# A rotary key with its weights loaded, column sums of pre-added squares, and an out projection without a meeting ahead of it

### What is the reference?

```python
def mixer_a(xn, w_in, conv_w, q_norm, w_q_up, kv_norm, w_kv_up, w_out):
    proj = xn @ w_in
    g_b, g_c, hv, c_q, c_kv, k_r = jnp.split(proj, [o1, o2, o3, o4, o5], axis=-1)  # c_q 768, c_kv 256, k_r 32 columns
    y_conv = g_b * short_conv(g_c * hv, conv_w)
    q = (rms_norm(c_q, q_norm) @ w_q_up).reshape(b, s, MLA_HEADS, MLA_NOPE + MLA_ROPE)
    ...
    kv = (rms_norm(c_kv, kv_norm) @ w_kv_up).reshape(b, s, MLA_HEADS, MLA_NOPE + MLA_V)
    k_rope = jnp.broadcast_to(rope(k_r[:, :, None, :], pos), (b, s, MLA_HEADS, MLA_ROPE))
    ...

def mixer_c(xn, w_in, pe_k, w1_k, w2_k, pe_v, w1_v, w2_v, w_out):
    ...
        return (g_blk[:, :, 0, :, :, None] * o_cmp + g_blk[:, :, 1, :, :, None] * o_slc
                + g_blk[:, :, 2, :, :, None] * o_win)
    ...
    return out @ w_out
```

### What does the change do?

The rotary key is computed transposed: its weights, split into KRH and KRL, are loaded, and the activations' high and low parts are streamed; ScalarE copies the result to KRT, and four transposes bring it back to rows. VectorE adds the six squared tiles of the query latent into one and the two of the key latent into one, so that eight products with ONES are left. Transposes and sums stand after the fourth product of the query projection. In the third mixer the four engines no longer meet after the last pair. The out projection has weight buffers of its own (CWH, CWL); VectorE subtracts part 0 ahead of the last pair's weights and part 1 before its gathering, and TensorE does the last spreads after part 0. ScalarE waits for the last gathering ahead of part 2.

```diff
@@ -366,6 +366,7 @@
     GBT, GCT, HVT, CQ, CKV = big(0, 4, T), big(2048, 4, T), big(4096, 4, T), big(6144, 6, T), big(9216, 2, T)
     YC, QM, KN, KM = GBT, big(2048, MLA_H, T), big(6144, NT, MLA_H, QK_D), big(12288, MLA_H, T)
     KRN, KR2, RT = big(10240, NT, 32), big(10368, NT, 32), big(10496, 3, 512)
+    KRT = BIG[0:32, 11520:12032]
     OT2, LSQ = big(6144, 4, T), NAT[:, :, :].rearrange("p a (c b) -> p (a c) b", c=2)
     QN = NAT[:, :, :].rearrange("p a b -> p (a b)")[:, 0:NT * 768].rearrange("p (a b) -> p a b", a=NT)
     KVN = HT[:, :, :].rearrange("p (a c) b -> p a (c b)", c=2)
@@ -424,6 +425,8 @@
 
         return nc.alloc_sbuf_tensor_at(name, shape, dt, offset=start)
 
+    KRH, KRL = (over(n_, big_at + (10496 + 256 * i) * F, [P, ND, 32], F32R) for i, n_ in enumerate(("KRH", "KRL")))
+
     Q2 = over("Q2", big_at, [P, ND, T])
     NKA = over("NKA", big_at + 4096 * F, [P, 2 * NSA_G, T], F32R)
     NKB = over("NKB", big_at + 8192 * F, [P, 2 * NSA_G, T], F32R)
@@ -460,6 +463,7 @@
     WT, CIH = over("WT", wh_at, [P, 2, T], F32R), over("CIH", wh_at + 1408 * F, [P, T], F32R)
     MX = over("MX", wh_at + 1024 * F, [P, NSA_H, NT, 6])
     FMX = over("FMX", big_at + 14880 * F, [P, NH1, NT, 4])
+    CWH, CWL = (over(n_, big_at + 2048 * i * F, [P, 2, 2, W], F32R) for i, n_ in enumerate(("CWH", "CWL")))
     RST, SUMS = over("RST", wl_at, [P, 3, T]), over("SUMS", wl_at + 1536 * F, [P, T])
     GS_, G = over("GSIG", ones_at, [48, T]), over("G", sw_at, [P, T])
     KCA, KCB = KCH, KCL
@@ -749,6 +753,11 @@
 
         BUFFERS = {"down0": (NHH, NHL), "down1": (NHH, NHL)}
 
+        def weight_buffers(stage):
+
+            return (CWH, CWL) if stage == "cout" else (WH, WL)
+
+
         def input_buffers(stage):
 
             return BUFFERS[stage] if stage in BUFFERS else (HTH, HTL)
@@ -897,7 +906,7 @@
 
                 if SPLIT[stage] + q > 1:
                     act.wait_ge(part_begun, part_no(stage, q, turn, parts_a_turn))
-                ins = nc.scalar.copy(WH[:, q % 2], halves_of(n, q))
+                ins = nc.scalar.copy(weight_buffers(stage)[0][:, q % 2], halves_of(n, q))
                 if stage in INPUTS:
                     if stage in BUFFERS:
                         m = GR["up" + stage[-1]] + q % 16 // 2
@@ -1206,12 +1215,15 @@
                     ins = nc.scalar.activation(LSQ[:, 4 * m + b, :], PB[4 - 4 * m + b][:, :], ACT.Square)
                 ins.then_inc(l_sq, 1)
 
+            nc.scalar.copy(KRH[:, :, :], SW[:, :, SW_KR:SW_KR + 32]).then_inc(narrow_high, 1)
             latent_squares(0)
             upto(20)
             latent_squares(1)
+            act.wait_ge(acc_done, g + 6)
+            nc.scalar.copy(KRT, PB[4][0:32, :]).then_inc(l_sq, 1)
             act.wait_ge(l_ms, 1)
             nc.scalar.activation(LRMS, LSUM, ACT.Sqrt).then_inc(l_rms, 1)
-            act.wait_ge(l_c, 2)
+            act.wait_ge(l_c, 3)
 
             evac(GR["qup"], lambda b: QN[:, b, 0:W], scale=lambda b: LRSTD[:, b:b + 1])
 
@@ -1348,8 +1360,11 @@
                         move_out(h, b)
                 if n < len(NSA_BLOCKS) and n % PER_HEAD == PER_HEAD - 1 and n // PER_HEAD + 2 < NSA_H:
                     max_row(n // PER_HEAD + 2)
-            meet(act, "act")
+            act.wait_ge(q_ready, NSA_H)
+            act.wait_ge(c_used, 13)
             upto = splitter(split, "cout", chunk_list("cout", 4))
+            upto(2)
+            act.wait_ge(c_used, 3 * NSA_H // 2 + 1)
             upto(6)
             half_squares("cout")
             upto(8)
@@ -1531,7 +1546,6 @@
                 high = NQA[0:DH, h % 4, :] if h % 2 == 0 else NQB[DH:P, h % 4, :]
                 nc.gpsimd.tensor_tensor(NQB[0:DH, h % 4, :], src, high.bitcast(F32), ALU.subtract).then_inc(q_ready, 1)
                 pool.wait_ge(q_ready, h + 1)
-            meet(pool, "pool")
 
 
         @blk.tensor
@@ -1581,14 +1595,14 @@
                         lhs, rhs = xp[:, kk, cols_of_b], wp[:, k, :]
                     yield pe.matmul(dst, lhs, rhs, start=(start and n == 0), stop=(stop_ and n == 2))
 
-            def split_group(g, stage, q0, kind, parts=4, wait_norm=None, midway=None, by_bank=False):
+            def split_group(g, stage, q0, kind, parts=4, wait_norm=None, midway=None, midway_at=2, by_bank=False):
 
                 await_set(g)
                 x = input_buffers(stage)
                 for m in range(parts):
                     q = q0 + m
                     pe.wait_ge(low_ready, part_no(stage, q) + 1)
-                    w = (WH[:, q % 2], WL[:, q % 2])
+                    w = tuple(t[:, q % 2] for t in weight_buffers(stage))
                     for b in range(4):
                         for k in range(2):
                             kk = 2 * (q % 2) + k if kind == "D" else 2 * m + k
@@ -1604,7 +1618,7 @@
                                     begin(ins, None)
                         if by_bank and m == parts - 1 and b < NT - 1:
                             ins.then_inc(bank_done, 1)
-                    if midway is not None and m == 2:
+                    if midway is not None and m == midway_at:
                         midway()
                 ins.then_inc(acc_done, 1)
 
@@ -2066,20 +2080,25 @@
                 split_group(GR["ain"] + m, "ain", 4 * m, "T", wait_norm=NORM_LOW["ain"] if m == 0 else None)
             g = GR["ain"] + 5
             await_set(g)
-            for i in range(NT):
-                for k in range(ND):
-                    for n, x in enumerate((HTH, HTL)):
-                        ins = pe.matmul(PB[4][:, i * 32:(i + 1) * 32], x[:, k, i * P:(i + 1) * P].bitcast(F32),
-                                        SW[:, k, SW_KR:SW_KR + 32], start=(k == 0 and n == 0), stop=(k == ND - 1 and n == 1))
+            pe.wait_ge(narrow_low, 2)
+            for k in range(ND):
+                for n, (w, x) in enumerate(((KRH, HTH), (KRH, HTL), (KRL, HTH))):
+                    ins = pe.matmul(PB[4][0:32, :], w[:, k, :], x[:, k, :], start=(k == 0 and n == 0),
+                                    stop=(k == ND - 1 and n == 2))
             ins.then_inc(acc_done, 1)
 
-            pe.wait_ge(l_sq, 2)
-            for i in range(NT):
-                for at_, tiles in ((i, range(6)), (NT + i, (6, 7))):
-                    for k in tiles:
-                        ins = pe.matmul(PB[5][:, 2 * at_:2 * at_ + 2], LSQ[:, k, i * P:(i + 1) * P], ONES[:, 0:2],
-                                        start=(k == tiles[0]), stop=(k == tiles[-1]))
-            ins.then_inc(l_sum, 1)
+            def rotary_keys_T_and_sums():
+
+                pe.wait_ge(l_sq, 3)
+                for i in range(NT):
+                    pe.transpose(PB[5][:, i * 32:(i + 1) * 32], KRT[:, i * P:(i + 1) * P], IDENT[0:32, 0:32])
+                pe.wait_ge(l_c, 2)
+                for m in range(2):
+                    for i in range(NT):
+                        at_ = 2 * (m * NT + i)
+                        ins = pe.matmul(PB[6][:, at_:at_ + 2], LSQ[:, 6 * m, i * P:(i + 1) * P], ONES[:, 0:2],
+                                        start=True, stop=True)
+                ins.then_inc(l_sum, 1)
 
             g, c = GR["qup"], CH["qup"]
             await_set(g)
@@ -2093,6 +2112,8 @@
                                         start=(m == 0 and k == 0), stop=(m == 1 and k == kk - 1))
                         if b == 0 and k == 0:
                             begin(ins, c + m)
+                    if m == 0 and b == 0:
+                        rotary_keys_T_and_sums()
             ins.then_inc(acc_done, 1)
             await_set(g + 1)
             await_chunk(c + 2)
@@ -2156,7 +2177,7 @@
             for m in range(2):
                 split_group(g + m, "cin", 4 * m, "T", wait_norm=NORM_LOW["cin"] if m == 0 else None)
             await_set(g + 2)
-            pe.wait_ge(narrow_low, 2)
+            pe.wait_ge(narrow_low, 3)
             for k in range(ND):
                 for n, (w, x) in enumerate(((SWGH, HTH), (SWGH, HTL), (SWGL, HTH))):
                     ins = pe.matmul(PB[0][0:48, :], w[:, k, :], x[:, k, :], start=(k == 0 and n == 0),
@@ -2323,11 +2344,14 @@
                         max_T(h + 2)
                 if n >= 2:
                     weighted(n - 2)
-            for b in range(3):
-                spread(NSA_H // 2 - 1, b)
-            meet(pe, "pe")
-            for half in range(2):
-                split_group(GR["cout"] + half, "cout", 4 * half, "D", by_bank=half == 1)
+
+            def last_pair():
+
+                for b in range(3):
+                    spread(NSA_H // 2 - 1, b)
+
+            split_group(GR["cout"], "cout", 0, "D", midway=last_pair, midway_at=0)
+            split_group(GR["cout"] + 1, "cout", 4, "D", by_bank=True)
             mlp(1, "cout")
 
 
@@ -2379,7 +2403,8 @@
             def split(stage, q, n, turn, parts_a_turn, chunks_a_turn):
 
                 dve.wait_ge(high_ready, part_no(stage, q, turn, parts_a_turn) + 1)
```

(24 more changed lines are left out.)

### Where does the old version spend its time?

The page is one execution under the profiler, slowest core; times in us unless marked ns, Lnnn a source line. Parts: engine busy times, 40 slices in busy tenths (PEclk is TensorE's granted clock), DMA queues, the critical chain, the costliest instruction groups (busy, mean ns, idle before and its releaser), DMA issues.

```text
span 2474.0 us, 26175 instructions
## 1 busy us (share of the span) xinstructions
PE 2274.8 (92%) x10188; PEld 1716.3 (69%) x10188; DVE 1225.9 (50%) x1667; ACT 925.4 (37%) x1434; POOL 180.4 (7%) x222
## 2 busy tenths in 40 slices
PE   6899999987999959998889999989999987999998
PEld 4667667655666637875668888878765556788887
DVE  5735543256777744225554454443345545544544
ACT  3434531244555523204441134343255454322343
POOL 0240000101000010001000000020222100000000
PEclk9999999998999979979999999999799998999999
DMA  9303124827999962210122232232000002223221
GB/s 348 110 18 137 35 97 139 345 77 283 370 380 373 380 227 86 73 51 30 49 79 94 94 102 90 97 106 91 29 1 1 1 1 68 94 87 101 101 86 68
DMA packets 148460, 309.40 MB, mean 125 GB/s; under 512 B 17774, under 2 KB 19699, under 8 KB 148341
## 3 DMA queue, kind: packets, MB, share of 16 engines
q1 hardware_dynamic: 120468, 229.75, 27.2%
q10 hardware_dynamic: 16500, 36.62, 4.3%
q0 software_dynamic: 11376, 41.42, 4.3%
HBM read 276.56 MB, written 30.99 MB: 124 GB/s over the span
## 4 chain that ended last, share of the span: by engine, by line
PE 79%; DVE 9%; DMA 5%; ACT 4%; issue 2%; POOL 1%; ACTq 0%; DVEq 0%; POOLq 0%; SPq 0%; PEldq 0%
PE PB L1582 51%; PE PB L2026 4%; PE PB L2288 3%; DMA BIG<-in_expert_w_down 3%; PE PB L1567 2%; PE PB L2264 1%; DVE WL L2382 1%; PE PB L2092 1%; PE PB L2072 1%; PE PB L1808 1%; PE PB L2265 1%; DVE CI L3145 1%; PE PB L2227 1%; DVE X L2442 1%; DVE NAT L2363 1%
## 5 line engine op out<-in xcount | busy, mean ns | idle before, releaser
L2382 DVE TENSOR_TENSOR WL<-RING,WH 128x1024 fp32r<-128x1024 f32 x232 | 286.2, 1234 | 666.2 <-ACT WH L900 391.1
L900 ACT CAST WH<-RING 128x1024 fp32r<-128x1024 f32 x232 | 243.4, 1049 | 871.3 <-PE PB L1582 846.9
L1582 PE MATMUL PB<-HTH,WH 128*128 128x512 f32 x1056 | 416.3, 394 | 13.3 <-DVE WL L2382 7.6
L1582 PE MATMUL PB<-HTL,WH 128*128 128x512 f32 x1056 | 413.7, 392 | 0.0
L1582 PE MATMUL PB<-HTH,WL 128*128 128x512 f32 x1056 | 413.5, 392 | 0.0
L1582 PEld LDWEIGHTS PB<-HTH,WH 128*128 128x128 f32 x1056 | 200.1, 189 | 58.3 <-issue 10.9
L1582 PEld LDWEIGHTS PB<-HTL,WH 128*128 128x128 f32 x1056 | 200.1, 189 | 42.0 <-issue 0.7
L1582 PEld LDWEIGHTS PB<-HTH,WL 128*128 128x128 f32 x1056 | 199.9, 189 | 41.9
L1582 PE MATMUL PB<-WH,NHH 128*128 128x512 f32 x512 | 199.4, 389 | 1.7 <-DVE NHL L2385 1.7
L1582 PE MATMUL PB<-WH,NHL 128*128 128x512 f32 x512 | 199.2, 389 | 0.0
L1582 PE MATMUL PB<-WL,NHH 128*128 128x512 f32 x512 | 199.2, 389 | 0.0
(11 more groups left out here) (495 smaller groups left out, 3476.7 us busy)
## 6 DMA issues: line engine op xcount, KB each, us to landing
RING<-in_mlp_w SPq DMA_DIRECT2D x64, 1024.0 KB, 5.1
RING<-in_expert_w_gate SPq DMA_DIRECT2D x32, 1024.0 KB, 7.3
RING<-in_expert_w_up SPq DMA_DIRECT2D x32, 1024.0 KB, 11.9
BIG<-in_expert_w_down ACTq DMA_DIRECT2D x15, 2048.0 KB
BIG<-in_ada_w SPq DMA_DIRECT2D x10, 2048.0 KB, 11.2
RING<-in_w_in SPq DMA_DIRECT2D x20, 1024.0 KB, 5.1
dispatch_rows<-BIG POOLq DMA_DIRECT2D x24, 512.0 KB, 16.1
RING<-in_a_w_in SPq DMA_DIRECT2D x10, 1024.0 KB, 5.1
```

Of the source, the lines that this page charges most:

```text
L900: ins = nc.scalar.copy(WH[:, q % 2], halves_of(n, q))
L1582: yield pe.matmul(dst, lhs, rhs, start=(start and n == 0), stop=(stop_ and n == 2))
L2382: ins = V.tensor_tensor(WL[:, q % 2], halves_of(n, q), WH[:, q % 2].bitcast(F32), ALU.subtract)
```

### How fast was the old version?

| of the profiled execution (2476.08 us, span 2474.0 us) | |
|---|---|
| TensorE busy | 2274.8 us, 92% of the span |
| VectorE, ScalarE, GpSimd busy | 1225.9, 925.4 and 180.4 us |
| chain that ended last | TensorE 79%, VectorE 9%, DMA 5%, ScalarE 4% |
| products of the key (line 2072), 128 | 345 to 350 ns each |
| products of the sums (line 2080), 64 | 352 ns each |
| cast of a weight part, 128x1024 (ScalarE, line 900) | 1049 ns each |
| subtraction of a weight part, 128x1024 (VectorE, line 2382) | 1234 ns each |
| weights of the last pair (VectorE), chain of waits | 2037.40 to 2043.1 us |
| three spreads of the last pair and their gathering | 2043.14 to 2048.7 us |

### What did the forecast say?

The prediction took TensorE to set the time in both changed places. About 29 us from the first mixer and 9 us from the third, together 38 us off 2481, gave a stated 2442 us, range 2431 to 2454.

### Did it help?

The kernel now needs 1.7% less time.

The changed kernel takes 2435.24 us, the median of 4 runs (2432.06 to 2439.64), against 2481.14 us before (2473.39 to 2481.33 in 4 runs of the same call). The ratio is 0.9825, 95% interval 0.9808 to 0.9842: faster by 39 to 48 us.

A forecast was written before the change was run, and what follows sets the result against it.

The forecast's parts named there:

- The key: First mixer, rotary key: 128 narrow products become 24 with 512 columns streamed, from 21.77 us to about 5.4 us.
- The sums: First mixer, sums of squares: 64 become eight at 0.21 us each, plus four transposes; 13.61 us before, about 2 us after.
- The clock: First query projection: full clock expected, 48 products at 0.43 us, about 20.6 us, 2.4 us less than before.
- VectorE's additions: First mixer: about 2.7 us of new additions while VectorE idled, ending near the projection's fourth product; 1 us of wait allowed.
- The third mixer: End of attention to out projection: part 0 runs while the last pair's row sums travel; gain 9 us, 6 to 11.
- The three spreads: Third mixer, TensorE after part 0 of the out projection: claimed to take about 4 us.
- VectorE's detour: Third mixer: subtracting part 0 first delays the last weights by about 3 us, counted as inside the gain.
- The strongest case against the forecast: First mixer: half clock through key and all three projections about doubles their 47 us, giving about 2490 us; no own chance.

### Why was the prediction right, and where a step of it missed?

The forecast was 2442 us, in a range of 2431 to 2454, faster with a chance of 0.95; the kernel took 2435.24 us against 2481.14.

The main cause is the first mixer: the rotary key's and the sums' narrow products, and the half clock that they brought on TensorE, cost 29.9 of the 39.4 us that the two changed stretches lost. These run from the key to the last of the query and key projections in the first mixer, and from the end of attention to the end of the program in the third. With the key's old form put back alone, the first of them grew from 52.6 to 70.6 us; with the sums' old form put back alone, to 64.6 us. The two costs, 18.0 and 12.0 us, add up to the whole, though the two parts touch: the old sums took 10.94 us behind the new key and 13.61 us behind the old one, and the projection lost 2 to 3 us to the clock in either run. The time at half clock adds up as well: 20.6 us with the old key alone, 13.8 us with the old sums alone, 34.3 us in the kernel before (granted clock 0.51, 0.52 and 0.50).

- The key. It was said to fall from 21.77 to about 5.4 us, by the price of the latent projection's products of the same shape. It takes 5.54 us. A record is one entry of the trace for a product. A narrow record of the key streams 32 columns behind a load of 128: at full clock 53 of them took 5.55 us and weight loads were busy for all of it. Records of the sums stream only 2 columns behind such a load and cost the same, 28 of them 2.91 us, so the load is what was paid. The new form streams 512 columns behind a load of 32, and loads are busy for 2.72 of 5.54 us. The Trainium skill, TensorE: Matmul & The Clock Gate, section "LDWEIGHTS (loading the stationary operand)", says that a load takes, in ns, its number of columns divided by 1.2. At full clock the trace agrees in the difference: loads of 32 columns show about 108 ns and loads of 128 columns 189 ns, 81 ns apart, where an estimate by the page for 96 columns gives 80 ns; each record by itself is some 82 ns longer than the page's figure. The Trainium skill's TensorEngine Tiling (Array Packing), under "When to Use Tiling", advises for a streamed side of 64 columns or fewer to swap the loaded and the streamed operand, together with column tiling; the swap alone is what this change did, and no run here has the tiling.
- The number format of the key. The change also went from plain float32 products to split ones, and no run has one without the other. An estimate from the projection's plain products, 0.43 us a record of 512 columns, puts the swapped key with eight plain products, 16 records, at 6.9 us, so the swap is most of the gain. Nor is plain float32 by itself what lowers the clock: the projection's plain products of 512 columns ran at 1.00.
- The sums. They were counted as eight products at 0.21 us each, with four transposes about 2 us; it is 1.88 + 0.37 = 2.25 us. This step was wrong twice, and it was luck that the errors cancelled. A plain float32 product is two records here: the "128" of the key were 64 products, the "64" of the sums 32, and the eight sums left are 16 records. And a record costs 0.105 us at full clock (16 took 1.68 us with the key's old form), not the half clock's 0.21.
- The clock. It was said to stay full through the projection, so that 23.02 us become 20.6. It did, and the projection takes 20.70 us. The half clock was read off for the sums alone; the old key, too, ran at half for 16.2 of its 21.8 us. At 0.105 us a record the old key would take 13.4 us and the old sums 6.7 at full clock; an estimate from these rows puts 8.4 + 6.9 us of them, and 2.3 us of the projection, to the half clock: about 17.6 of the 29.9 us. Half of the 34.3 us at a granted clock of 0.50 is 17.2 us, which agrees. Fewer records give the other 12.3.
- VectorE's additions. I allowed 1 us of wait for them. They end at 1050.74 us, 1.4 us before TensorE has done the four products ahead of the transposes, and no wait was seen.
- The third mixer. 9 us were forecast and 9.5 came. Part 0, the first quarter of the out projection's first half, was said to start some 6.2 us after attention, 4.5 us of it for its casts and subtractions and the rest not named, and to take about 8.5 us; it started after 5.8 us, with 1.3 us ahead of the casts, and took 8.36. The three spreads of the last pair's row sums took 2.7 us, not 4, as the clock was full again by then: a spread's product took 0.47 us, against 0.76 to 0.80 at half clock before. VectorE's detour was said to delay the last weights by about 3 us; their inversion began 5.7 us after attention, 2.6 us later than before. Part 2 waited about 0.7 us for the last gathering, which I had not counted. The reason held: with the last pair finished ahead of part 0, the meeting still gone, 7.0 us were lost again.
- The strongest case against the forecast, half clock through the key and all three projections, did not come: the granted clock is 1.00 in the key and both later windows.

The sum was 38 us (taken off 2481 it gives 2443, one more than was stated), and the changed stretches lost 39.4; no term was far off. The median moved by 45.9 us. Of the 43.9 us between the two profiled spans 4.5 us lie outside the changed stretches, 3.2 of them ahead of the key. They arise long before it: the same cast on ScalarE starts at 175.36 us in the kernel before and at 172.24 us in the changed one, and over the first 200 us the granted clock is 0.91 and 0.94. No term of the forecast stands for these 4.5 us. In the traces of six kernels with the same work of TensorE ahead of it the key begins anywhere from 1043.1 to 1049.4 us, which looks like the scatter of runs; but the three with the new key begin it first, by 1043.9 us, and each kernel has one trace, so that it is no more than scatter is not shown. The interval of the ratio, 39 to 48 us, just reaches the 39.4.

### What carries over to other kernels?

When a product has few columns on one side, look at which side is loaded: a chain piece with weight loads busy for its whole length is paid per load, and loading the narrow side can make it several times shorter. Here 21.77 us became 5.54, where the old form would have taken an estimated 13.4 us even at full clock. Judge a stretch by its granted clock too, since a fully busy TensorE can sit at half clock and hand that on to the work behind it; here that was, by the estimate, 17.6 of the first mixer's 29.9 us. Where engines meet only because a short serial tail must end, look for a part of the next stage that does not need the tail: the overlap gave 7.0 us, the missing meeting with separate weight buffers 2.5.

### What was not expected of the hardware?

The clock fell although TensorE was busy in the whole stretch, and at different times into a narrow stretch: 5.6 us into the key in the kernel before, 5.8 with the key's old form, 2.9 us into the sums that followed the new key. A price at full clock thus held for the first 53 records of one narrow stretch and for only 28 of another. The fall costs the successor as well: the first four products of the projection took 3.43 us at full clock, 5.54 behind the old key and 6.25 behind the old sums.
